# A hybrid decoder layer on eight cores: LC quarters between evictions, four pairs of table buffers, sample states turned in the front, past rows turned later, x tiles loaded during the mix, w_up in runs of 256 columns

## The chip, the cores and the metric

The kernel runs as one program on all eight cores of one Trainium2 chip. Each core computes one prompt sequence (2048 tokens) and 16 of the 128 short sample sequences (8 tokens each), 2176 tokens in all, with the whole set of weights. Nothing is exchanged between cores. The metric is the device time of the slowest core in microseconds. A core has TensorE (PE), VectorE (DVE), ScalarE (ACT), GpSimd (POOL) and SyncE (SP); POOL and SP also issue the DMAs here, POOL those that convert f32 to bf16 on the way.

## The reference

With D_MODEL 1024, one layer:

```
mod = silu(c) @ w_ada + b_ada            # shift, scale, gate for the mixer; the same for the FFN
h   = rms_norm(x) * (1 + scale_m) + shift_m
z   = h @ w_in                           # [S5 input 512 | u 512 | v 512 | gate_a 1024 | gate_b 1024]
y5, h_last = s5_scan(s5_u, h0, ...)      # 32 groups x 64 complex states, 16 channels each
za  = gelu(y5) @ w_s5_glu + b;  y_a = za[:1024] * sigmoid(za[1024:])
yg, v = gmlp_gate(gelu(u), gelu(v), ...) # causal 128 x 128 mixing per chunk, 8 heads
x   = x + gate_m * ((sigmoid(g_a) * y_a + sigmoid(g_b) * (yg @ w_gm_out)) @ w_out)
h2  = rms_norm(x) * (1 + scale_f) + shift_f
up  = h2 @ w_up                          # 5632 columns, then a causal depthwise conv of width 3
x   = x + gate_f * ((gelu(conv_gate) * conv_val) @ w_down)
y   = rms_norm(x)
```

The S5 scan starts from a given complex state for the sample sequences and the convolution from two past rows. Final states, the last two up-projected rows and the normed v are returned too.

## The kernel before

Five stages follow each other, with a barrier of all engines between them; within a stage each engine runs its own list of instructions, written out by hand, and they meet at semaphores.

**Front** (`stage_front`). Tokens are handled in four blocks of 512 and a sample block of 128. `turn(b)` (L284) turns x tiles by matmuls with a diagonal that holds 1/rms (`dg`, written by `diag`, L585); each of its eight groups is one of three PSUM banks, evicted in turn by ACT (L394) and DVE (`evict`, L591) into hT. `proj(b)` (L311) multiplies hT with the S5 columns of w_in; ACT evicts that (`u_evict`, L400) into uT. Beside this the S5 matrices are made: `wp_group` on DVE (L523, L529), then `la_kc(i)` on PE (L237, L244), whose results ACT copies (`la`, L382) and DVE masks (`kc`, L543); `lc_group` on DVE (L558, L564) makes the output matrices LC. `factors` and `table_angle` (L457, L577) make the angles of rotation tables, ACT takes their sine (`table`, L387), SP stores them to DRAM (L172). Two buffers E serve the four quarters of the table, so a table angle waits for an earlier store. `row(j)` (L318, L416, L204) makes rows of the modulation for later stages: POOL loads w_ada columns into one buffer, PE multiplies, ACT copies, POOL adds the bias and stores. ACT's `stats` (L374, L378) is the sum of squares and root of one x tile. DVE's list after the blocks is: table_angle(0), lc_group(0), sample, table_angle(1), lc_group(1), and so on to lc_group(3).

**S5** (`stage_s5`). For pairs of heads n = 0 to 7, PE computes the states' input (`la`, L861), DVE rotates it by the table, scans (L1078), rotates back (L1060 to L1093), and PE forms the outputs (`y`, L907 and L913), which ACT passes through gelu (L996). The sample states arrive as rows and are turned by PE (L929), copied by ACT and multiplied by DVE (`states`, L1035 to L1042) inside pair 0. The past rows of the convolution come in four parts through one buffer `pst`; each is turned by PE (`past`, L884) and copied by ACT. PE's order is la(0), states, la(1), past(0), mod(4), la(2), past(1), y(0, 0 to 2), la(3), and so on. VectorE needs la(n) for pair n.

**Mix** (`stage_mix`). gMLP per tile of 128 tokens, then 40 items (column block m, token block b) of five matmul groups each, whose weights POOL loads (`load_mw`), while SP loads w_out and its gated version is made in eight pieces (L1528, L1406).

**Output** (`stage_out`). For 17 tiles: PE multiplies by w_out (L1615), DVE adds to x (L1657), ACT sums squares, DVE norms (L1675, L1679), PE turns back (L1624). SP loads x tiles into seven buffers and the modulation rows at the start of the stage, and stores x1. POOL loads the first four pieces of w_up (L1158, L1159) behind tiles 6, 8, 10 and 12.

**FFN** (`stage_ffn`). Part 0 has 22 units of gate and value columns (128 each) for 1024 tokens, part 1 the same for the rest and the samples. A unit's weights sit in one of NW = 4 slots; slot n % 4 is loaded again when unit n - 4 is done:

```
def load_up(n):
    part, i = divmod(n - NW, 22)
    e.wait_ge(s_ps, n_up[("up", part, i, "v" if part == 0 else "s")])
    K.load_wu(e, n)
```

POOL issues these, and eight pieces of w_down (704 KB) behind units 2 to 9, ahead of its products aT (L1762). L1858 is the up matmul, L1851 its sample part, L1870 the down matmul.

## Time and profile before

| | |
|---|---|
| median of 3 runs | 1216.62 us (1213.63, 1216.62, 1255.02) |
| profiled execution | 1216.94 us, span of the slowest core (core 2) 1215.4 us |
| spans of the cores | 1188.6 to 1215.4 us; granted clock 0.928 to 0.938 |
| busy share of the span | PE 86%, PEld 46%, DVE 63%, ACT 41%, POOL 28% |
| stages on core 2, from its first instruction | front 0 to 195.7, S5 to 313.8, mix to 606.9, output to 691.7, FFN to the end |
| longest waits of PE | barrier before S5 25.1, past rows 17.4, w_ada 15.6, hr 10.9, w_up 10.0 |
| PE waits for w_up, FFN part 0, cores 0 to 7 | 5.2, 3.8, 10.0, 5.6, 6.3, 4.4, 1.7, 4.9 us |
| DMA issues, median to landing | w_up 256 KB 5.8 us, w_down 704 KB 23.7, x 512 KB 8.5, table store 512 KB 2.8, table load 6.3 |

The share of busy time is a mean over stages with different limits; a stage is read by which wait ends last in it. Times of rows are microseconds from the start of the span.

### The profile page before, as it was taken

The page shows a single profiled execution, that of the slowest core. Times are in us where ns is not written, and L with a number is a line of the kernel's source. Part 1 is how long each engine was busy: PE and PEld are TensorE (multiplying, and loading weights), DVE is VectorE, ACT ScalarE, POOL GpSimd, SP SyncE. Part 2 cuts the span into 40 slices and gives each one's busy share as a digit, 9 for nine tenths or more (in the row PEclk, how much of TensorE's full clock was granted, in tenths as well). Part 3 has the DMA queues.
Part 4 walks back from the last instruction along what each step waited for, and adds up shares of the span by engine and source line. Part 5 has one row for each costly group of instructions (what it writes and reads, how often), then busy time and mean ns, then how long its engine had stood idle before and what let it go on. Part 6 is the DMA issues. An engine that isn't in the chain of part 4 may idle for free. (4 is left out here: it accounts for less than half of the span.)

```text
span 1215.4 us, 18949 instructions; the slowest of 8 cores (1188.6 to 1215.4 us)
## 1 busy us (share of the span) xinstructions
PE 1043.8 (86%) x6448; PEld 559.1 (46%) x6544; DVE 765.1 (63%) x1228; ACT 495.6 (41%) x729; POOL 342.0 (28%) x315
## 2 busy tenths in 40 slices
PE   2698743399799989999989699889999999997997
PEld 2576522144556544444444344334444455554443
DVE  5644576879466545555569577557532899997332
ACT  2643431055444434454445354334411555553111
POOL 3000010221410021111002267546322655642222
PEclk9898885578899989999999899999999999999999
DMA  9953256745730073544089999998333866640222
GB/s 156 209 155 54 38 142 139 158 73 104 80 59 1 2 70 40 74 66 48 1 288 251 221 136 132 136 106 82 36 113 112 122 69 64 65 49 17 79 110 98
DMA packets 179499, 120.23 MB, mean 99 GB/s; under 512 B 126404, under 2 KB 163044, under 8 KB 179340
## 3 DMA queue, kind: packets, MB, share of 16 engines
q0 software_dynamic: 148336, 52.47, 40.6%
q1 hardware_dynamic: 31068, 66.53, 17.6%
q8 instruction: 54, 0.88, 0.3%
q14 instruction: 41, 0.34, 0.1%
HBM read 147.28 MB, written 23.61 MB: 141 GB/s over the span
## 5 line engine op out<-in xcount | busy, mean ns | idle before, releaser
L1858 PE MATMUL pp<-hT,gy_region 128*128 128x512 bf16 (+1 forms) x1374 | 309.8, 381 | 13.6 <-DMA gy_region<-w_up 10.0
L1858 PEld LDWEIGHTS pp<-hT,gy_region 128*128 128x128 bf16 x1408 | 136.3, 98 | 178.3 <-issue 19.2
L1870 PE MATMUL pp<-wdn,aT 128*128 128x512 bf16 x733 | 160.8, 379 | 3.2 <-DVEq L2044 2.4
L1762 POOL TENSOR_TENSOR aT<-Cg,Cv 128x1024 bf16<-128x1024 f32 (+1 forms) x44 | 103.3, 2347 | 72.4 <-DVE Cv L1974 40.1
L1870 PEld LDWEIGHTS pp<-wdn,aT 128*128 128x128 bf16 x748 | 73.1, 98 | 90.3 <-issue 2.5
L1158 POOL DMA_DIRECT2D gy_region<-w_up x44 | 41.1, 934 | 166.7 <-DVE xtB L1657 101.3
L1774 POOL TENSOR_TENSOR x1t<-x1t,yt 128x512 f32<-128x512 f32 x34 | 43.0, 1266 | 131.2 <-DVE yt L2011 131.2
L1922 ACT ACTIVATE junk<-x1t 128x1024 bf16<-128x1024 f32 x17 | 18.0, 1056 | 146.2 <-POOL x1t L1774 146.2
L1511 DVE SCALAR_TENSOR_TENSOR tB<-tB,tZ 128x512 f32<-128x512 f32 (+1 forms) x40 | 24.4, 611 | 79.1 <-ACT tZ L1397 79.1
L1895 ACT ACTIVATE Cv<-pp,bcv,wc 128x1024 f32<-128x1024 f32 (+1 forms) x44 | 52.7, 1198 | 52.6 <-PE pp L1858 52.4
L1895 ACT ACTIVATE Cg<-pp,bcv,wc 128x1024 f32<-128x1024 f32 (+1 forms) x44 | 52.8, 1201 | 49.5 <-PE pp L1858 49.4
L1329 PE MATMUL pp<-hT,wga 128*128 128x512 bf16 (+1 forms) x315 | 66.3, 352 | 4.8 <-DMA wyb<-w_gm_out 4.4
L1344 PE MATMUL pp<-hT,wgb 128*128 128x512 bf16 (+1 forms) x313 | 64.5, 346 | 0.4
L1615 PE MATMUL pp<-wo_gated,mergedT 128*128 128x512 bf16 x249 | 58.2, 384 | 2.1 <-PEq L1222 1.6
L2011 DVE TENSOR_TENSOR yt<-pp,gf_bc 128x512 f32<-128x512 f32 x34 | 23.4, 688 | 55.1 <-PE pp L1870 52.7
L1911 ACT ACTIVATE Cg<-Cg 128x1024 f32<-128x1024 f32 (+1 forms) x44 | 46.2, 1049 | 21.7 <-DVE Cg L1974 20.4
L861 PE MATMUL pp<-uT,LA 32*128 32x272 bf16 x256 | 26.9, 389 | 29.9 <-PEq L46 25.1
L1965 DVE SCALAR_TENSOR_TENSOR Cg<-pp,wc,Cg 128x1023 f32<-128x1023 f32 x22 | 28.2, 1282 | 38.6 <-ACT Cg L1895 38.6
L1329 PEld LDWEIGHTS pp<-hT,wga 128*128 128x128 bf16 x320 | 29.1, 99 | 35.6 <-issue 6.2
L1393 ACT ACTIVATE tA<-pp 128x512 f32<-128x512 f32 (+1 forms) x40 | 21.3, 532 | 56.2 <-PE pp L1329 56.2
L1344 PEld LDWEIGHTS pp<-hT,wgb 128*128 128x128 bf16 x320 | 29.0, 98 | 30.2
L284 PE MATMUL pp<-dg,xt 128*128 128x128 f32 x256 | 34.9, 296 | 5.9 <-DVE dg L585 5.9
(326 smaller groups left out, 1884.7 us busy)
## 6 DMA issues: line engine op xcount, KB each, us to landing
gy_region<-w_up POOLq DMA_DIRECT2D x88, 256.0 KB, 5.8
xt<-x SPq DMA_DIRECT2D x17, 512.0 KB, 8.5
xtB<-x SPq DMA_DIRECT2D x17, 512.0 KB, 8.0
x_scratch<-xtB SPq DMA_DIRECT2D x17, 512.0 KB, 9.7
x1t<-x_scratch SPq DMA_DIRECT2D x17, 512.0 KB, 3.2
y<-x1t SPq DMA_DIRECT2D x17, 512.0 KB, 2.6
wad<-w_ada POOLq DMA_DIRECT2D x8, 1024.0 KB, 12.7
wdn<-w_down POOLq DMA_DIRECT2D x8, 704.0 KB, 23.7
```

What stands on the lines that cost most here:

```text
L284: ins = e.matmul(pb[g % 3][:, tt * 128:(tt + 1) * 128], xt[t % NX][:, k * 128:(k + 1) * 128], dg[t % NX][:], start=True, stop=True)
L1158: e.dma_start(out=K.wu[n % K.NW][:, :, 0, :], in_=cw(K.wup[:, i * 128:(i + 1) * 128])).then_inc(K.s_wu[n % K.NW], 16)
L1329: ins = e.matmul(pb[0][:, 0:tn], wga[r][:, k, :], hT[:, k, t0:t0 + tn], start=(k == 0), stop=(k == 7))
L1344: ins = e.matmul(pb[1][:, 0:tn], wgb[r][:, k, :], hT[:, k, t0:t0 + tn], start=(k == 0), stop=(k == 7))
L1615: ins = e.matmul(pb[2 * (t % 2) + h], mergedT[:, k, t * 128:(t + 1) * 128], w[:, k, h * 512:(h + 1) * 512], start=(k == 0), stop=(k == 7))
L1762: e.tensor_tensor(aT[:, i, 0:m], Cg[n % 2][:, 0:m], Cv[n % 2][:, 0:m], ALU.mult).then_inc(s_at, 1)
L1774: e.tensor_tensor(x1t[m % 2][:, sl], x1t[m % 2][:, sl], yt[:, sl], ALU.add).then_inc(s_yr, 1)
L1858: ins = e.matmul(ps[:, c0:c0 + n_], W[:, k, half, :], h2T[:, k, t0 + c0:t0 + c0 + n_], start=(k == 0), stop=(k == 7))
L1870: ins = e.matmul(ps[:, h * 512:(h + 1) * 512], aT[:, kc, loc:loc + 128], wdn[:, kc, h * 512:(h + 1) * 512], start=(kc == 0), stop=(kc == 21))
L1895: e.activation(C[:, 0:m], pp[at[un] % 4][:, halo:halo + m], AF.Identity, bias=bcv[:, c:c + 1], scale=wc[:, c, 2:3]).then_inc(s_tap, 1)
L1911: e.activation(Cg[n % 2][:, 0:m], Cg[n % 2][:, 0:m], AF.Gelu_apprx_tanh).then_inc(s_ge, 1)
L1965: e.scalar_tensor_tensor(C[:, 1:NA], ps[:, 0:NA - 1], wc[:, c, 1:2], C[:, 1:NA], ALU.mult, ALU.add).then_inc(s_t1, 1)
```

## The change

Six edits in one. In the front: LC groups 0 to 2 are cut in quarters that DVE does between the evictions of blocks 0 to 2, table quarter 0 stands so in block 3; table quarters 1 to 3 use x tiles 1 to 6 as buffers, which are free after turn 3; w_p group 2 goes ahead of the modulation and group 3 behind block 1; ACT's statistics stand between the u evictions; each row product stands one block earlier; the diagonals have four buffers; the sample states are loaded, turned and multiplied here. In S5: the state steps go, and each past part is turned later. In the mix: SP loads the first four x tiles and two modulation rows of the output stage, which gets eleven x buffers. In the FFN: w_up in two slots of 256 + 256 columns.

```
@@ stage_front: SP
                 for t in range(NX):
                     e.dma_start(out=xt[t][:], in_=K.x[t * 128:(t + 1) * 128, :]).then_inc(s_x[t], 16)
+                for h in range(2):
+                    e.dma_start(out=stn[h][0:16, :], in_=K.sre[:, h * 1024:(h + 1) * 1024]).then_inc(s_st, 16)
+                    e.dma_start(out=stn[h][16:32, :], in_=K.sim[:, h * 1024:(h + 1) * 1024]).then_inc(s_st, 16)
@@ buffers
-        dg = [mk("dg%d" % i, [128, 128]) for i in range(NX)]
+        dg = [mk("dg%d" % i, [128, 128]) for i in range(4)]
+        ktmp = E[1][:, 0:512].rearrange("p (q c) -> p q c", q=4)
+        EB = [E] + [[xt[2 * i + 1], xt[2 * i + 2]] for i in range(3)]
+        stn = [E[i][0:32, :] for i in range(2)]
@@ PE
-                        if q == 0 and 1 <= b <= 3:
-                            e.wait_ge(s_rev, b)
+                        if q == 0 and b < 4:
+                            e.wait_ge(s_rev, b + 1)
+                        if b == 0 and q == 1:
+                            e.wait_ge(s_sT, 1)
+                def states_turn():
+                    e.wait_ge(s_st, 64)
+                    for pr in range(16):
+                        ins = e.transpose(pb[7][:, pr * 32:(pr + 1) * 32], stn[pr // 8][:, (pr % 8) * 128:(pr % 8 + 1) * 128], ident[0:32, 0:32])
+                    ins.then_inc(s_tst, 1)
                 turn(0)
+                states_turn()
                 la_kc(2)
                 la_kc(3)
+                row(0)
                 turn(1)
                 proj(0)
-                row(0, 0)
+                row(1)
                 la_kc(4)
                 la_kc(5)
                 turn(2)
                 proj(1)
-                row(1, 1)
+                row(2)
...
                 proj(2)
-                row(2, 2)
+                row(3)
                 turn_sample()
                 proj(3)
                 proj(4)
-                row(3, 4)
@@ ACT
-                def u_evict(b):
+                def u_evict(b, tiles=()):
                     for q in range(4):
+                        stats(tiles[q:q + 1])
                         e.wait_ge(s_ups, 4 * b + q + 1)
                 evict(0)
+                e.wait_ge(s_tst, 1)
+                e.copy(K.sT[:].rearrange("p a r n -> p (a r n)"), pb[7]).then_inc(s_sT, 1)
                 la(2)
                 la(3)
+                row(0)
                 evict(1)
-                u_evict(0)
-                row(0)
-                stats(range(8, 12))
+                u_evict(0, range(8, 12))
+                row(1)
...
                 table(0)
                 u_evict(3)
+                table(1)
                 u_evict(4)
-                table(1)
-                row(3)
@@ DVE
+                def lc_quarter(jg, i):
+                    if i < 2:        # two of the four products
+                        for k in (2 * i, 2 * i + 1):
+                            e.tensor_tensor(wv[k], p2(A_, 2 * jg + 1), w2(C_[:]), ALU.mult).then_inc(s_v, 1)
+                        return
+                    ri = i - 2       # then one pair of halves of LC
+                    for gi in range(2):
+                        e.tensor_tensor(K.LC[sl, 2 * jg:2 * jg + 2, ri, :, gi * 16:(gi + 1) * 16], wv[2 * ri][sl], wv[2 * ri + 1][sl], ALU.subtract).then_inc(s_v, 1)
...
-                        if qq:
-                            e.wait_ge(s_to[ti], 16 * qq)
+                        if qq and ti == 0:
+                            e.wait_ge(s_tr, 32)
-                def evict(b):
+                def evict(b, quarter, group):
                     for k in range(1, 8, 2):
+                        if k > 1:
+                            quarter(group, k // 2 - 1)
                         g = 8 * b + k
                         e.wait_ge(s_tr, g + 1)
                         e.tensor_scalar(hT[:, k, b * 512:(b + 1) * 512], pb[g % 3], ...).then_inc(s_evd, 1)
+                    quarter(group, 3)
 the order after the change:
   kc(1); wp_group(2); modulation; diag 0-3; evict(0, LC 0); kc(2), kc(3); diag 4-7; evict(1, LC 1);
   wp_group(3); states; diag 8-11; kc(4), kc(5); evict(2, LC 2); factors; diag 12-15; kc(6), kc(7);
   evict(3, table 0); diag(16); table_angle(1); sample; table_angle(2); lc_group(3); table_angle(3)
@@ stage_s5: PE (ACT in the same order)
                 la(0)
-                e.wait_ge(s_st, 32)
-                ... the turn of the states
                 la(1)
-                past(0)
+                la(2)
                 mod(4)
-                la(2)
-                past(1)
                 y(0, range(3))
                 la(3)
+                past(0)
                 y(0, range(3, 8))
                 mod(5)
                 la(4)
                 fin_rows(0)
-                past(2)
+                past(1)
...
                 fin_rows(1)
-                past(3)
+                past(2)
...
                 fin_rows(2)
+                past(3)
@@ stage_s5: SP
-                    if n in (3, 4, 6):
-                        b = {3: 1, 4: 2, 6: 3}[n]
-                        e.wait_ge(s_tps, {1: 2, 2: 3, 3: 5}[b])
+                    if n in (4, 5, 7):
+                        b = {4: 1, 5: 2, 7: 3}[n]
+                        e.wait_ge(s_tps, 2 * b - 1)
                         past_in(b)
@@ stage_mix: SP, behind the last w_out load
+            e.wait_ge(s_yg, 17)
+            for t in range(3):
+                e.dma_start(out=K.x_p[t][:], in_=K.x[t * 128:(t + 1) * 128, :]).then_inc(K.s_xp[t], 16)
+            e.wait_ge(s_wos, 7)
+            e.wait_ge(s_wo, 7)
+            e.dma_start(out=K.gs_p[:], in_=K.modrow[0:1, 2048 + 2 * D:2048 + 3 * D].to_broadcast([128, D])).then_inc(K.s_obc, 16)
...          (the same for sh_p and x tile 3 behind the eighth piece)
@@ w_up
-    K.NW = 4
+    K.NW = 2
+    def load_wu(e, d):
+        i = d % 11
+        e.dma_start(out=K.wu[d % K.NW][:, :, 0, :], in_=cw(K.wup[:, i * 256:(i + 1) * 256])).then_inc(K.s_wu[d % K.NW], 16)
+        e.dma_start(out=K.wu[d % K.NW][:, :, 1, :], in_=cw(K.wup[:, DFF + i * 256:DFF + (i + 1) * 256])).then_inc(K.s_wu[d % K.NW], 16)
@@ stage_out: POOL
-                    e.wait_ge(s_x1, 2 * (6 + 2 * n) + 2)
+                    e.wait_ge(s_x1, 2 * (6 + 4 * n) + 2)
@@ stage_ffn: POOL
-                def load_up(n):
-                    part, i = divmod(n - NW, 22)
+                def load_up(d):
+                    part, i = divmod(2 * (d - NW) + 1, 22)
                 for i in range(22):
-                    load_up(i + NW)
-                    if 2 <= i < 10:
-                        load_wdn(i - 2)
+                    if i % 2:
+                        load_up(i // 2 + NW)
+                    if i % 2 == 0 and 2 <= i < 18:
+                        load_wdn(i // 2 - 1)
                     mult(0, i)
```

## Rows read from the trace of the kernel before

**Rows 1.** The page: TensorE's busy share in 40 equal slices, in tenths.

```profile
PE 2698743399799989999989699889999999997997
```

**Rows 2.** Busy time by stretch: stretch, length, PE, PEld, DVE, ACT, POOL, PEclk, DMA, GB/s.

```profile
150.00:195.70 45.70, 14.50 (x89) 7.77 (x88) 37.13 (x46) 14.65 (x19) 5.35 (x6) 0.72 0.41 118
195.70:250.00 54.30, 26.08 (x207) 15.67 (x208) 34.37 (x56) 7.31 (x8) 8.98 (x9) 0.50 0.74 149
...
720.00:760.00 40.00, 39.84 (x184) 18.10 (x186) 30.16 (x24) 19.18 (x18) 30.29 (x24) 1.00 1.25 129
760.00:800.00 40.00, 31.13 (x139) 13.39 (x140) 23.26 (x19) 15.15 (x14) 20.43 (x15) 1.00 1.34 137
```

**Rows 3.** VectorE in order of time, front: start, duration, what, idle before and its releaser.

```profile
52.86 0.44 DVE L508 TENSOR_TENSOR modT<-pp,bg 128x272 f32<-128x272 f32 x1 [3.96 <-PE pp L227]
...
164.10 1.23 DVE L457 TENSOR_TENSOR E<-F 128x1024 f32<-128x1024 f32 x1 [5.73 <-DMA scr_tab<-E]
...
169.93 3.85 DVE L564 TENSOR_TENSOR LC<-wvt 64x512 bf16<-64x512 f32 x4
...
184.05 2.55 DVE L457 TENSOR_TENSOR E<-F 128x1024 f32<-128x1024 f32 x2
...
188.79 0.69 DVE L558 TENSOR_TENSOR wvt<-APr,CTr 128x512 f32<-128x512 f32 x1
...
191.20 2.91 DVE L564 TENSOR_TENSOR LC<-wvt 64x512 bf16<-64x512 f32 x4
```

**Rows 4.** TensorE in order of time, the front and the start of S5.

```profile
94.60 1.51 PE L237 MATMUL pp<-ident,gy_region 128*128 128x128 f32 x8 [4.62 <-ACT LA L382]
...
167.41 3.23 PE L318 MATMUL pp<-wad,cT 128*17 128x512 bf16 x8 [5.66 <-DMA wad<-w_ada]
195.75 3.81 PE L861 MATMUL pp<-uT,LA 32*128 32x272 bf16 x32 [25.11 <-PEq L46]
```

**Rows 5.** An eviction on VectorE, and the starts of two tiles' statistics on ScalarE.

```profile
59.83 0.81 DVE L591 TENSOR_SCALAR hT<-pp,modT 128x512 bf16<-128x512 f32 x1 [0.98 <-PE pp L284]
...
87.75 1.05 ACT L374 ACTIVATE junk<-xt 128x1024 bf16<-128x1024 f32 x1
...
89.19 1.04 ACT L374 ACTIVATE junk<-xt 128x1024 bf16<-128x1024 f32 x1
```

**Rows 6.** S5 stage, VectorE and TensorE in order of time.

```profile
205.94 0.42 DVE L1035 TENSOR_TENSOR G_pair<-sT,s5small 128x256 f32<-128x256 f32 x1 [3.37 <-ACT sT L984]
...
249.76 1.22 DVE L1060 TENSOR_TENSOR P_pair<-pp,E 128x1024 f32<-128x1024 f32 x1 [10.59 <-PE pp L861]
...
240.50 1.35 PE L884 MATMUL pp<-ident,past_gy 32*128 32x32 f32 x11 [17.39 <-DMA past_gy<-scv]
```

**Rows 7.** Output stage, TensorE's first matmuls and VectorE's additions to x.

```profile
606.94 10.52 PE L1615 MATMUL pp<-wo_gated,mergedT 128*128 128x512 bf16 x47 [1.61 <-PEq L1222]
...
611.57 1.29 DVE L1657 TENSOR_TENSOR xtB<-pp,xtB 128x512 f32<-128x512 f32 x2 [4.54 <-DMA xtB<-x]
...
620.71 1.28 DVE L1657 TENSOR_TENSOR xtB<-pp,xtB 128x512 f32<-128x512 f32 x2
...
630.19 1.28 DVE L1657 TENSOR_TENSOR xtB<-pp,xtB 128x512 f32<-128x512 f32 x2
...
634.32 1.28 DVE L1657 TENSOR_TENSOR xtB<-pp,xtB 128x512 f32<-128x512 f32 x2
```

**Rows 8.** Waits, TensorE for w_up: us in total, times, longest.

```profile
PE pp L1858 <- DMA gy_region<-w_up: 10.0, 5, 2.7
```

**Rows 9.** From issue to landing by line: w_up (L1158), w_ada (L198), past rows (L772).

```profile
DMA to landing us min/median/max: 4.2/4.6/24.8
...
DMA to landing us min/median/max: 10.6/11.3/13.6
...
DMA to landing us min/median/max: 2.6/9.1/10.6
```

**Rows 10.** A row sum on GpSimd in the front.

```profile
171.57 1.66 POOL L204 TENSOR_TENSOR mod_row<-mod_row,bada_row 17x512 f32<-17x512 f32 x1 [16.58 <-ACT mod_row L416]
```

More of the change, by code:

```diff
@@ L430, in _ @@
                 evict(2)
-                u_evict(1)
-                row(1)
-                stats(range(12, 16))
+                u_evict(1, range(12, 16))
+                row(2)
                 la(6)
@@ new lines, in lc_group, with table_quarter @@
+                def lc_group(jg):
+                    for i in range(4):
+                        lc_quarter(jg, i)
+                def table_quarter(qq, i):
+                    ti = i % 2
+                    f16 = F[:, 0, 4 * qq:4 * qq + 4, :].unsqueeze(3).to_broadcast([128, 4, 16, 16])
+                    f1 = F[:, 1 + ti, 4 * qq:4 * qq + 4, :].unsqueeze(2).to_broadcast([128, 4, 16, 16])
+                    if i < 2:
+                        if qq and ti == 0:
+                            e.wait_ge(s_tr, 32)
+                        tt(EB[qq][ti][:].rearrange("p (a b c) -> p a b c", b=16, c=16), f16, f1, ALU.add)
+                    else:
+                        e.wait_ge(s_v, n - 1 + ti)
+                        e.scalar_tensor_tensor(EB[qq][ti][:], EB[qq][ti][:], 1.0, EB[qq][ti][:], ALU.is_ge, ALU.subtract).then_inc(s_ta, 1)
@@ L552, in lc_group, with table_angle, states @@
+                def table_angle(qq):
+                    for i in range(4):
+                        table_quarter(qq, i)
+                def states():
                     nonlocal n
                     e.wait_ge(s_v, n)
-                    if jg == 0:
-                        e.wait_ge(s_lcz, 1)
-                        e.wait_ge(s_CT, 10)
-                    for i, (A_, C_) in enumerate(((APr, CTr), (APi, CTi), (APr, nCTi), (APi, CTr))):
-                        e.tensor_tensor(wv[i], p2(A_, 2 * jg + 1), w2(C_[:]), ALU.mult).then_inc(s_v, 1)
@@ new lines, in states, with a8 @@
+                    e.wait_ge(s_sT, 1)
+                    t1, t2, t3, t4 = (wvt[:, i * 256:(i + 1) * 256].rearrange("p (a n) -> p a n", n=16) for i in range(4))
+                    def a8(i):
+                        return K.small[:, i, :].unsqueeze(2).to_broadcast([128, 16, 16])
+                    e.tensor_tensor(t1, K.sT[:, :, 0, :], a8(2), ALU.mult).then_inc(s_v, 1)
+                    e.tensor_tensor(t2, K.sT[:, :, 1, :], a8(1), ALU.mult).then_inc(s_v, 1)
+                    e.tensor_tensor(t3, K.sT[:, :, 1, :], a8(2), ALU.mult).then_inc(s_v, 1)
@@ L990, in fin_rows, with y @@
                     turned(stp[:, q * 512:(q + 1) * 512], pb[7][0:32, :])
-                def y(q):
-                    for j in range(8):
+                def y(q, js=range(8)):
+                    for j in js:
                         e.wait_ge(s_yps, 8 * q + j + 1)
@@ L996, in y @@
                         e.activation(out, pb[y_bank(q, j)][:, 0:NCH], AF.Gelu_apprx_tanh).then_inc(s_y, 1)
-                turned(sT[:].rearrange("p a r n -> p (a r n)"), pb[7])
+                mod(4)
+                y(0, range(3))
                 past(0)
-                mod(4)
-                past(1)
-                y(0)
+                y(0, range(3, 8))
                 mod(5)
                 fin_rows(0)
-                past(2)
+                past(1)
                 y(1)
@@ L1007, in _ @@
                 fin_rows(1)
-                past(3)
+                past(2)
                 y(2)
@@ L1011, in _ @@
                 fin_rows(2)
+                past(3)
                 y(3)
@@ L1561, in stage_out @@
         eps = mk("eps_b", [128, 1])
-        s_bc = [K.sem("o_mod_bc_in%d" % i) for i in range(2)]
-        s_x = [K.sem("o_x_slot%d" % i) for i in range(NX)]
+        s_bc = [K.s_obc, K.sem("o_mod_bc_in1")]
+        s_x = K.s_xp + [K.sem("o_x_slot%d" % i) for i in range(4, NX)]
         s_st = [K.sem("o_store_slot%d" % i) for i in range(NX)]
@@ L1795, in _ @@
                 for i in range(22):
[L1796 to L1797 removed]
+                    if i % 2 and 11 + i // 2 + NW < 22:
+                        load_up(11 + i // 2 + NW)
                     if i:
```

175 lines of the change are left out of this document (76 added, 99 removed).

## The prediction

> **What bounds the kernel now.** I read the list of cores, then the page's busy table and slices: TensorE is busy 86% of the span, so most stages are its own, and the slices where its digit drops are the places to look [rows 1]. They are the front's last 45 us, the first half of the S5 stage, and short holes at the start of the output stage and inside the FFN. The busy time by stretch says the same in numbers [rows 2]: from 150 to 195.7 us TensorE works 14.5 of 45.7 us, VectorE 37.1; from 195.7 to 250 TensorE works 26.1 of 54.3 at a granted clock of 0.50.
>
> **Front.** The order of time on VectorE [rows 3] shows its tail: after the last turn (ends 142.5) come four table angles and four LC groups and the sample rows, and only then, at 194.1, may the stage end. The second table waits 5.73 us for its buffer's store. TensorE ended its last row product at 170.6 and then waits 25.1 us for the barrier [rows 4]. Earlier, VectorE idles 0.98 us between two evictions of a turn [rows 5], because two groups of a turn take 1.79 us. TensorE's own holes in the blocks are waits for LA, which ScalarE copies only after four tiles of statistics (4.62 us in block 1, the like in block 2), and for the diagonals behind KC [rows 4].
>
> **S5.** VectorE is the stage's chain; it stands still 3.37 us for the turned states, works 2.1 us on them, and later 10.59 us for TensorE, which itself stood 17.39 us for the past rows [rows 6]: their load is issued at 229.7, after a bias load, and lands 10 us later, and LA 3 and the first y products are queued behind that turn.
>
> **Output stage.** VectorE first waits 4.54 us for x [rows 7], then for a modulation row. **FFN.** TensorE waits for w_up in five places, 10.0 us in all [rows 8].
>
> **The change, part by part** (profiled execution: 1216.94 us, span 1215.4, so 1.5 outside; the median of the runs is 1216.62, the same thing).
>
> *w_p group 2 ahead of the modulation.* VectorE idled 3.96 us there for TensorE [rows 3]. The group has the shape of an LC group, four products in 2.4 us and four halves in 2.9, 5.3 in all; the 1.3 us of range reduction leave the same place. So the modulation moves by 0.2 us, and 5.3 us leave block 1.
>
> *LC quarters between evictions.* One quarter is two products of 0.60 us or two halves of 0.73 [rows 3]: 1.2 to 1.5 us in a hole of 0.98. Each turn's last eviction moves by about 1.1 us and a last quarter of 1.5 follows it. The turn itself isn't slowed: it has three banks, and a group waits only for the eviction three groups back. What is late instead is the KC behind it, by about 1 us. Off the tail come three groups of 5.3 us, two of which took 6.3.
>
> *Statistics between the u evictions.* A tile costs 1.44 us [rows 5] and now stands ahead of each u eviction; I let TensorE slip 0.5 us for it. But LA is copied when it is ready, so both waits, 9.6 us, nearly go. Late next are the KCs on VectorE: in block 1 it does quarter 1.5, w_p group 3 5.3, states 2.1 and diagonals 1.9 first. Walking the queues with these durations I get turn 2 from 96.4 (was 100.5) to 104.5 (110.2, it started at a low clock), turn 3 from 121 to 129 (was 133.5 to 141.6): 12 us gained. In block 2 the factors (8.7) keep VectorE until 118.4 and are the bound.
>
> *States and rows.* Sixteen small transposes cost TensorE 1.0 us and ScalarE 0.6 us; the four added loads on the SP queue stand behind eight x tiles and before tile 8, which waits for turn 0 at 63 anyway: 2 us of issue, hidden. Each w_ada row is now wanted one block earlier. Such a load lands in 11.3 us [rows 9]: the first, issued at 53.2, is wanted at 70; the second is issued at about 75.4 and wanted at 87.5, 1 us to spare; nothing, and up to 3 us if it is late. Row 3 leaves the end (it waited 5.66 us there [rows 4]). Halved diagonals cost nothing: their turn is over when they are written.
>
> *The tail.* Table 0 goes between the evictions of turn 3 (1.14 in a hole of 0.98). From the last eviction (130.5): 1.2, diagonal 0.5, table 1 4.8, to 137.3; then the sample product waits for TensorE, which does projection 2, row 3 and the sample turn in the 10 us after turn 3: 139.2. Sample 2.6, table 2 4.8, LC 5.3, table 3 4.8: 157. Then half a sine (1.15) and a store of 2.8: 161, where before VectorE's 194.1 came last. **Front: 33 us less** (26 to 38).
>
> What speaks against it: GpSimd's four row sums now meet VectorE at work. Before, the four LC halves beside one took 3.85 us, elsewhere 2.91 [rows 3, 10]: about 1 us each; three of the four sums already met such work, so I add nothing, and 3 us for the range. The Trainium skill's page SBUF — State Buffer, section Who interferes with whom, has the rule: a VectorE instruction with two SBUF inputs contends with a GpSimd instruction that reads SBUF, and the later one blocks fully. By that rule all four sums of 1.26 us would be paid, 5 us; the trace agrees with the mechanism and shows three paid already.
>
> *S5.* First pair: 3.37 + 2.1 = 5.5 us gone. The past rows are turned after LA 3, when the load (10.6 us at most [rows 9]) is long in, so the 10.59 us stall shrinks to some tenths: 10.3. One past turn (1.35 us at the low clock [rows 6]) goes between the last state rows and the last y products: +1. Past 1 is now issued when table buffer 3 is free, about 9 us before it is wanted; 1 us late would still hide behind VectorE's chain. **S5: 15 less** (11 to 17).
>
> *Output.* Tiles 0 to 3 and both rows are there. TensorE ends tile 2 at 617.5, where VectorE can take it instead of 620.71; tile 4 comes at 625.9 instead of 630.19, after which both engines run 4.13 us per tile as before [rows 7]. The prefetch runs 549 to 585 beside one last weight load of the mix with 20 us to spare: hidden. **4.3 less** (2 to 7.5).
>
> *w_up.* The same bytes in half as many loads with packets twice as long. A slot is refilled two units (13.8 us) before use instead of three (20.7). GpSimd issues half as often: nothing, it wasn't late. While w_down flowed, 0.52 + 0.72 MB were asked for per 6.91 us, 180 GB/s, and 129 to 137 came [rows 2]: with that backlog loads took up to 24.8 us to land, against a median of 4.6 [rows 9], and it cost the 10 us. Now 1.05 + 0.72 MB are asked per 13.8 us, 128 GB/s. That is just below what came. The nearest row for a load of 1 MB is w_ada's, 11.3 us, 13.6 at most [rows 9]: in time, with little over. I take 7 of the 10 us as gained; ends +10 (waits grow) and -10. On the page DMA: Bandwidth & Descriptors, section Specifications, the Trainium skill puts the shortest transfer at line rate at 512 B, which the new w_up packets just reach. Its fit (section Anatomy of one DMA) gives 3.2 us for 512 KB, an estimate by which no load would be late and all 10 us come back; the trace's median of 4.6 us for 256 KB is already over it. The slowest core after may be one with less to gain here (core 4 waits 6.3 us): **6 less**.
>
> Nothing else is touched: mix, w_down products and the end keep their times. Sum: 33 + 15 + 4.3 + 6 = 58.3; 1216.9 - 58.3 = **1158.6 us**.
>
> **Rivals.**
> 1. *The blocks don't tighten.* KC, diagonals and row loads hold TensorE as before and only the tail's 16 to 18 us of LC, 5.7 of waiting and a table's 3.6 go, less 6 that quarters and states cost: front 20. For it: each block is one chain through both engines, and my walk leaves VectorE no slack in two of them. 1216.9 - 20 - 25.3 = 1171.6.
> 2. *S5 finds another stall.* LA 3 or LA 4 come late, since y products now stand before both and the clock is 0.50 there; my walk leaves 1 us spare for LA 4. Only the 5.5 us go: 1168.
> 3. *Slower: w_up too late.* Place: units 4 to 19 of FFN part 0, eight double loads. If they all land like the worst before, after 24.8 us, each makes TensorE wait 11 us, 88 in all: 1158.6 + 6 + 88 = 1253. It decides the sign from a mean landing of 13.8 + 52/8 = 20.3 us. Against: the asked rate falls from 180 to 128 GB/s. A milder form, 2 to 5 us each, gives 1181 to 1205.
> 4. *A moved piece isn't hidden in the new place*, prefetch beside the mix or row 1 late: a few us, inside the range.
>
> **Chances.** Forecast 0.66, its own range 1149 to 1168; rival 1 0.14; rival 2 0.09; the milder form of 3 0.08, half of it above 1192; 3 in full 0.03. The low end adds the upper ends of the terms (-4 front, -2 S5, -4 FFN): 1148. The high end takes in rivals 1 and 2 and stops short of 3: 1178. What a measurement tells from no change is about 2%, 24 us: below 1192 faster, above 1241 slower. Faster 0.93, same 0.04, slower 0.03.
>
> **What would show it.** S5's first LA at 162 to 166 us instead of 195.7; no buffer wait of a table angle; LA waits of TensorE under 2 us each; P of pair 3 within 1 us of pair 2's end; S5 101 to 108 us from its first LA to the mix's first v product, 118.7 before; the first residual right behind its product; w_up landing under 13 us with fewer and shorter waits. It would be wrong if the front ends after 175, if the past wait reappears under another name, or if w_up waits exceed 10 us.

## The result and the profile after

The changed kernel takes **1162.33 us** (median of four runs, 1158.21 to 1164.58). Its ratio to the kernel before is **0.956** (95% interval 0.951 to 0.962): 4.4% faster. In a second series on another chip the unedited kernel gave 1161.88 us, ratio 0.952 (0.949 to 0.955). The forecast was 1158.6 us, 3.7 us lower. In some executions the cores of one die show a lower granted clock and take longer; ratios leave these out, so that a median may stand above what its ratio says.

The first three lines are the page's head and two rows of its slices, the last three the landing times at its end.

```profile
span 1163.0 us, 18966 instructions; the slowest of 8 cores (1146.6 to 1163.0 us)
...
PE   2499936888999989999999799999999999997996
...
PEclk9889965678999989999999799999999999998998
...
gy_region<-w_up POOLq DMA_DIRECT2D x44, 512.0 KB, 7.6
...
wad<-w_ada POOLq DMA_DIRECT2D x8, 1024.0 KB, 14.5
wdn<-w_down POOLq DMA_DIRECT2D x8, 704.0 KB, 8.6
```

The three slices at 3 and 4 around the end of the front [rows 1] are one at 3 and one at 6 now. Two holes stay that the change doesn't touch: slice 15, in the mix, and slice 23, where the FFN starts; the clock digit falls in both.

The page shows one core, and the slowest core is another one now (core 1, before core 2). So I took from the order of time of every core when TensorE starts each stage. Medians of the eight cores of the profiled execution, in us; S5 is counted from its first LA product to the mix's first u product. That is 4 to 5 us later than the mix's very first product, the v product that the prediction counted to; counted to that one, S5 went from 119.4 to 103.9 us. Medians of stages don't add up exactly to the median of the spans:

| | before | after | gain | forecast |
|---|---|---|---|---|
| front: S5's first LA at | 194.8 | 166.8 | 28.0 | 33 |
| S5 | 123.8 | 108.8 | 15.0 | 15 |
| mix | 287.3 (281.7 to 290.4) | 284.2 (281.5 to 289.7) | 3.1 | 0 |
| output stage | 84.0 (80.9 to 85.0) | 79.9 (all cores) | 4.1 | 4.3 |
| FFN | 519.3 | 513.2 | 6.1 | 6 |
| span, median core | 1208.8 | 1151.7 | 57.1 | 58.3 |
| span, slowest core | 1215.4 | 1163.0 | 52.4 | 58.3 |

Two things are off: the front by 5 us, and the slowest core by another 5, since it now stands 11.3 us above the median core, before 6.6. On core 1 the mix takes 5.5 us and S5 3.8 us more than at the median, which is most of it. But that is one execution: in the four of the changed kernel the slowest core (1, 3, 1 and 3) stood 3.5 to 11.3 us above the median one.

**The front.** VectorE of core 1, in order of time (start, length, engine, line, output<-input; in brackets the idle time before it and what ended it):

```profile
50.99 0.69 DVE L559 TENSOR_TENSOR KC<-pp,bm 128x512 bf16<-128x512 f32 x1 [5.71 <-PE pp L250]
...
56.93 0.44 DVE L524 TENSOR_TENSOR modT<-pp,bg 128x272 f32<-128x272 f32 x1
...
105.42 0.81 DVE L643 TENSOR_SCALAR hT<-pp,modT 128x512 bf16<-128x512 f32 x1 [1.10 <-PE pp L290]
...
107.34 0.81 DVE L643 TENSOR_SCALAR hT<-pp,modT 128x512 bf16<-128x512 f32 x1
...
143.36 0.69 DVE L726 TENSOR_TENSOR wvt<-pp,modT 128x512 f32<-128x512 f32 x1 [2.47 <-PE pp L298]
...
158.88 2.35 DVE L603 SCALAR_TENSOR_TENSOR xt<-xt 128x1024 f32<-128x1024 f32 x2
167.04 0.10 DVE L1073 MEMSET HS<- 128x8 bf16 x2 [5.81 <-PEq L46]
174.27 1.22 DVE L1084 TENSOR_TENSOR P_pair<-pp,E 128x1024 f32<-128x1024 f32 x1 [7.14 <-DMA E<-scr_tab]
...
184.83 1.22 DVE L1084 TENSOR_TENSOR P_pair<-pp,E 128x1024 f32<-128x1024 f32 x1 [0.31 <-DVE fin_p L1113]
```

No table waits for its buffer any more, and evictions of a turn stand 1.93 us apart, a little more than before [rows 5], with a quarter of LC between them and no idle time. But VectorE idles 5.71 us ahead of KC 1, the modulation comes at 56.9, and after VectorE's last table (158.88 + 2.3) the next stage starts only 5.8 us later. In S5 the 3.37 us and 10.59 us stalls [rows 6] are gone: all pairs but the first follow at 0.31 us, on every core. TensorE on the same core has no LA wait left in the blocks (4.62 us before [rows 4]; one of 3.75 us stays at 45.5 us, ahead of the modulation):

```profile
100.39 1.04 PE L243 MATMUL pp<-ident,gy_region 128*128 128x128 f32 x8
101.50 2.02 PE L250 MATMUL pp<-CP,gy_region 128*128 128x128 f32 x16
103.36 7.31 PE L290 MATMUL pp<-dg,xt 128*128 128x128 f32 x64
```

In the FFN no core waits for w_up (1.7 to 10.0 us before; 10.0 on core 2 [rows 8]).

### The profile page after: what moved, and what is told of

Same layout as the page of the kernel before. It is cut to its first block and busy times, and to the rows that moved or that the text cites. A ratio compares the mean times of both kernels' runs of the same rounds, so it can differ in the third digit from the quotient of the medians.

```text
span 1163.0 us, 18966 instructions; the slowest of 8 cores (1146.6 to 1163.0 us)
## 1 busy us (share of the span) xinstructions
PE 1048.0 (90%) x6544; PEld 558.9 (48%) x6544; DVE 764.0 (66%) x1228; ACT 498.0 (43%) x729; POOL 301.5 (26%) x271
## 3 DMA queue, kind: packets, MB, share of 16 engines
q0 software_dynamic: 102576, 52.47, 35.6%
## 5 line engine op out<-in xcount | busy, mean ns | idle before, releaser
L1904 PE MATMUL pp<-wdn,aT 128*128 128x512 bf16 x748 | 163.5, 382 | 2.3 <-DVEq L2078 2.3
L1186 POOL DMA_DIRECT2D gy_region<-w_up x22 | 20.5, 933 | 127.0 <-DVE xtB L1690 92.1
L2050 DVE RECIPROCAL rs_all<-rs_all 128x1 f32<-128x1 f32 x17 | 2.8, 164 | 57.2 <-ACT rs_all L1958 57.2
```

The lines of the kernel that those rows point to most:

```text
L1904: ins = e.matmul(ps[:, h * 512:(h + 1) * 512], aT[:, kc, loc:loc + 128], wdn[:, kc, h * 512:(h + 1) * 512], start=(kc == 0), stop=(kc == 21))
```

## The experiments

Each changes the changed kernel; the "first LA" is S5's, as the median of the eight cores, beside 166.8 us of the changed kernel.

### w_up in single units (e1)

```diff
-    K.NW = 2                                  # two slots of 256 columns
+    K.NW = 4                                  # four slots of 128 columns
-                    if i % 2:
-                        load_up(i // 2 + NW)
+                    load_up(i + NW)
```

> The changed kernel with w_up loaded as before, one 128-column unit per load into four slots, but the eight w_down pieces kept at every second unit. It parts the two halves of the w_up change: runs twice as long, and half the bytes asked for at a time. Theory A (the rate asked for was the cause: 0.52 + 0.36 MB per 6.9 us is 128 GB/s, as in the changed kernel): no wait of TensorE for w_up over 1 us, FFN 511 to 514 us on every core, the total within 3 us of the changed kernel's 1162. Theory B (the short runs were the cause): the waits come back, 4 to 10 us in all, FFN 517 to 523, total 1166 to 1172.

Ratio 0.954 (0.951 to 0.957), 1163.66 us; no wait for w_up on any core; FFN 513.0 us at the median. Theory A. The longer runs buy room, not time: the software queue's share is 41.3% with short runs and 35.6% with long ones, and no wait for that queue is left on TensorE.

### w_down asked for at every unit (e2)

```diff
-                    if i % 2 == 0 and 2 <= i < 18:
-                        load_wdn(i // 2 - 1)
+                    if 2 <= i < 10:
+                        load_wdn(i - 2)
```

> The changed kernel with its 256-column w_up loads, but the w_down pieces asked for as before, one in each of units 2 to 9: 180 GB/s asked for 55 us. Theory A (the rate asked for was the cause): the waits for w_up are back, and longer than before, since a slot is refilled only two units ahead: 10 to 20 us in all, FFN 520 to 533. Theory B (the short runs were the cause): the same bytes come faster in 512-byte runs, no wait over 1 us, w_down lands in under 15 us at the median, FFN 511 to 514.

Ratio 0.964 (0.961 to 0.967), 1175.81 us. w_down lands in 20.3 us at the median (8.6 in the changed kernel). The view of waits of TensorE, core 4 (total us, times, longest):

```profile
PE pp L1892 <- DMA gy_region<-w_up: 10.2, 3, 3.5
```

Waits of 4.9 to 10.2 us on all cores, less than the 10 to 20 I expected; FFN 521.3 us at the median, 8 more. Short runs with w_down at every unit, the kernel before, took 519.3. With e1 this settles it: of the two halves of the edit, spacing the w_down pieces is the whole gain.

### w_p group 2 cut in two around the modulation (e4)

```diff
+                wp_group(2, 0)          # its four products
                 kc(1)
-                wp_group(2)
                 modulation()
...
                 for t in range(4):
                     diag(t)
+                wp_group(2, 1)          # its four halves
```

> The changed kernel with w_p group 2 cut in two: its four products (2.4 us) stand right behind KC 0, where VectorE idles 4 to 7 us for TensorE, and its four halves (2.9 us) behind the modulation and the diagonals of block 0. My theory (the group's 5.3 us stood between KC 1 and the modulation, and the idle time was ahead of KC 1): the modulation starts within 0.5 us of the end of the last w_ada product or 1.5 us after KC 1, at 52 to 54.5 us on every core (53.6 to 59.2 in the changed kernel, median 56.5), turn 0 starts 2 to 3 us earlier at the median, and the front's end with it: S5's first LA at 163 to 166 in place of 166.7 at the median, total 1157 to 1161. Rival (block 0 is bound further on, by the evictions or KC 2, and takes the gain back): the modulation moves, the front's end doesn't, total 1162.

Ratio 0.951 (0.948 to 0.954). The modulation starts at 53.6 us at the median (56.5), the first LA at 162.9. Core 1, VectorE:

```profile
49.88 0.69 DVE L538 TENSOR_TENSOR wvt<-APi,pastT 128x512 f32<-128x512 f32 x1
52.78 0.69 DVE L562 TENSOR_TENSOR KC<-pp,bm 128x512 bf16<-128x512 f32 x1 [2.22 <-PE pp L250]
54.48 0.44 DVE L524 TENSOR_TENSOR modT<-pp,bg 128x272 f32<-128x272 f32 x1 [1.01 <-PE pp L233]
```

The theory holds for the front: 3.9 us. The ratio can't be told from those of the changed kernel (0.956 and 0.952): the mix took 285.8 us at the median, 1.6 more than in its first series and as much as in its second (e0).

### The tail in another order (e5)

```diff
                 table_angle(1)
+                table_angle(2)
                 sample()
-                table_angle(2)
-                lc_group(3)
                 table_angle(3)
+                lc_group(3)
```

> The changed kernel with the last four jobs of VectorE in the order table 2, sample rows, table 3, LC 3 (it was sample rows, table 2, LC 3, table 3). My theory (VectorE stood 2.47 us for the sample turn, and after its own end the stage still waits 5.8 us for the last table's sine and store): table 2 fills the wait and LC 3 lies beside the sine and store, so 2 to 2.5 us and some 4 us go: S5's first LA at 159 to 162 in place of 166.7 at the median, total 1155 to 1158. Rival (TensorE's last projection or ScalarE's queue of u evictions and sines ends the stage): the first LA comes no earlier than 164.

Ratio 0.953 (0.948 to 0.958), first LA at 164.3: a gain of 2.5 us where I expected about 6, and the rival's reason (ScalarE's queue) is the right one. Core 2, ScalarE, and behind it VectorE:

```profile
155.47 0.27 ACT L417 CAST uT<-pp 128x128 bf16<-128x128 f32 x1 [0.18 <-PE pp L319]
155.63 4.26 ACT L403 ACTIVATE xt<-xt,nhalf 128x1024 f32<-128x1024 f32 x4
```

```profile
143.48 3.42 DVE L603 SCALAR_TENSOR_TENSOR xt<-xt 128x1024 f32<-128x1024 f32 x2
...
156.55 2.91 DVE L585 TENSOR_TENSOR LC<-wvt 64x512 bf16<-64x512 f32 x4
...
165.15 0.10 DVE L1073 MEMSET HS<- 128x8 bf16 x2 [5.69 <-PEq L46]
```

LC 3 covers the last sine, but four sines now stand in a row behind the last u eviction, and the stage is still 5.7 us behind VectorE's end (159.5).

### LC groups back in the tail (e6)

```diff
-                evict(0, lc_quarter, 0)
+                evict(0, lambda *a: None, 0)       # the same in blocks 1 and 2
...
                 table_angle(2)
+                lc_group(0)
+                lc_group(1)
+                lc_group(2)
                 lc_group(3)
```

> The changed kernel with LC groups 0 to 2 whole again behind the last turn (sample rows, table 2, LC 0 to 3, table 3) and nothing between the evictions of blocks 0 to 2. It adds 15.9 us of VectorE to the tail and takes the quarters out of the blocks, which cost 1.1 us ahead of each turn's last eviction and 1.5 behind it. My theory (blocks 1 and 2 are partly VectorE's chain, partly TensorE's): the last turn starts 3 to 7 us earlier than with the quarters and S5's first LA comes 9 to 13 us later than in the changed kernel, at 175 to 180 (median of the cores; 166.8 there), total 1170 to 1176. Rival 1 of the prediction (quarters only shift work, the blocks take the time back): first LA within 5 us of the changed kernel's.

Ratio 0.966 (0.963 to 0.968), 1176.39 us, first LA at 179.3: 12.5 us later. The last turn starts at 121.2 us at the median instead of 125.9. So the quarters cost the blocks 4.7 us and take 15.9 off the tail. Rival 1 falls.

### Two table buffers (e8)

```diff
-        EB = [E] + [[xt[2 * i + 1], xt[2 * i + 2]] for i in range(3)]
+        EB = [E] * 4
-                        if qq and ti == 0:
-                            e.wait_ge(s_tr, 32)
+                        if qq:
+                            e.wait_ge(s_to[ti], 16 * qq)
```

> The changed kernel with one pair of table buffers for all four tables, each table waiting for the store of the one before; the order of the work is the changed one. My theory (four pairs are needed more than before, since table 1 now stands 5 us behind the last eviction while ScalarE takes table 0's sines only behind the u rows and modulation row 3): table 1 waits 10 to 14 us for its buffer, table 2 some 2 to 5 more, and S5's first LA comes 12 to 17 us later, at 179 to 184. Rival (table 0 is early enough for its store to be gone when table 1 wants the buffer, and the four pairs bought nothing): no wait over 1 us, first LA as in the changed kernel.

Ratio 0.961 (0.958 to 0.965), 1173.41 us, first LA at 178.4, 11.6 us later. The view of waits, VectorE of core 1 up to 185 us (total, times, longest):

```profile
DVE E L473 <- DMA scr_tab<-E: 14.2, 3, 12.2
```

The four pairs are needed, a little less than I worked out.

### Statistics in a row again (e9)

```diff
-                u_evict(0, range(8, 12))
+                u_evict(0)
                 row(1)
+                stats(range(8, 12))                # the same for blocks 2 and 3
```

> The changed kernel with ScalarE's statistics of four x tiles in a row again, behind the u evictions and the modulation row and ahead of the LA copies, and no longer one between two u evictions. Theory A (TensorE stood for these LA copies): it waits 4 to 5 us for LA in blocks 1 and 2 each, and S5's first LA comes 5 to 9 us later, at 172 to 176 (median of the cores). Theory B (blocks 1 and 2 are VectorE's chain in the changed kernel, and the LA waits were cover for it): the waits are back in the trace, but the first LA comes less than 3 us later.

Ratio 0.964 (0.960 to 0.968), 1176.92 us, first LA at 175.3, 8.5 us later: theory A. TensorE of core 1 up to 185 us:

```profile
PE pp L243 <- ACT LA L398: 9.0, 2, 4.9
```

9.0 us of waits on this core, 9.5 to 9.6 on the other seven, cost 8.5. The blocks are TensorE's chain here. Taken one at a time, e6, e8 and e9 cost 32.6 us together, more than the 28 that the whole front gained: the parts lean on each other.

### Past rows where they were (e7)

```diff
                 la(1)
+                past(0)
+                mod(4)
                 la(2)
-                mod(4)
+                past(1)
                 y(0, range(3))
                 la(3)
-                past(0)                            # loads and copies moved alike
```

> The changed kernel with the past rows in the S5 stage loaded, turned and copied where they were before: row 0 behind LA 1, row 1 behind LA 2 and ahead of the first y products. The states stay in the front. My theory (TensorE's queue stood for the load of past 1, and LA 3 and the y products behind it): the 10 us wait of VectorE ahead of the fourth pair is back, the stage from its first LA to the mix's first product is 8 to 11 us longer than in the changed kernel (median 108.8), total 1170 to 1173. Rival (the wait was tied to the states, their turn and their six sums, and the load is earlier without them): the stage is less than 4 us longer.

Ratio 0.959 (0.956 to 0.962), 1169.86 us. The stage takes 116.0 us at the median, 7.2 more, a little under the 8 to 11 I expected, and up to 122.1 on the slow cores. Core 1:

```profile
PE pp L931 <- DMA past_gy<-scv: 18.1, 1, 18.1
```

VectorE's wait ahead of its fourth pair is back with 6.1 to 12.7 us on the eight cores. The rest of the 15 us, 7.8, I put down to the states and what else left the stage; no run takes these back.

### Three repairs in one (e10)

```diff
+                        for qq, ti in sines[q:q + 1]:
+                            table(qq, (ti,))       # in u_evict, behind each copy
...
-                u_evict(3)
-                table(1)
+                u_evict(3, (), ((1, 0), (1, 1), (2, 0), (2, 1)))
                 u_evict(4)
-                table(2)
                 table(3)
```

That beside the edits of e4 and e5.

> The changed kernel with three repairs: w_p group 2 cut in two around the modulation (it gave 3.9 us at the front's end), the tail in the order table 2, sample rows, table 3, LC 3 (it gave 2.5 us, where ScalarE with four sines in a row, 4.3 us, came last), and ScalarE's sines of tables 1 and 2 taken one at a time between the u evictions of block 3, so that only table 3's two are left at the end. My theory: the gains add and the sines' 2.2 us come to them: S5's first LA at 158 to 161 (median of the cores; 166.8 in the changed kernel), total 1151 to 1157, ratio to the kernel before 0.943 to 0.949. Rival (something after the front gives the gain back, as the loads of the mix's second set of weights, for which TensorE waits 1.6 to 3.9 us at about 400): first LA earlier by 6 us but total 1158 or more.

Ratio 0.951 (0.947 to 0.956), first LA at 158.2: 8.6 us earlier, as expected. On core 2 the next stage starts 2.08 us behind VectorE's end (5.83 in the changed kernel). But the FFN starts only 2.3 us earlier at the median, at 636.8 us (639.1), or 5.3 earlier at the mean of the cores, and the ratio is no better than that of e4 and misses the 0.943 to 0.949 I expected. It went as the rival says, in part. The mix takes 287.0 us (284.2, and 285.8 in the second series). TensorE of core 0 of this kernel, then core 2 of the changed kernel, at the mix's third set of weights:

```profile
397.14 2.97 PE L1371 MATMUL pp<-hT,wga 128*128 128x512 bf16 x8 [2.20 <-DMA wyb<-w_gm_out]
399.91 1.67 PE L1376 MATMUL pp<-gy_region,wz 128*128 128x512 bf16 x4
401.42 1.03 PE L1381 MATMUL pp<-gy_region,wz 128*128 128x512 bf16 x4
```

```profile
397.75 1.89 PE L1367 MATMUL pp<-hT,wga 128*128 128x512 bf16 x8 [1.66 <-DMA wyb<-w_gm_out]
399.47 1.03 PE L1372 MATMUL pp<-gy_region,wz 128*128 128x512 bf16 x4
```

After the wait of 2.20 us eight products take 2.97 us and four take 1.67; after the one of 1.66 they take 1.89 and 1.03. The busy time by stretch says the same: granted clock 0.92 from 398 to 418 us on the first (a mean of stretches at 2.4 and at 1.2 GHz), 1.00 from 402 to 422 on the second.

### One wait for each weight tile of the mix (e12)

```diff
-                if n == FIRST_OF[m]:
-                    e.wait_ge(K.s_mw[r], 80 * (m // 2 + 1))    # all five tiles
+                def loaded(j):
+                    if n == FIRST_OF[m]:
+                        e.wait_ge(K.s_mw[r][j], 16 * (m // 2 + 1))
+                loaded(0)                                       # wga; loaded(1) ahead of wz2, and so on
```

That beside the three repairs, with the tiles loaded in the order of their use.

> The changed kernel with the three repairs of the front and one in the mix: the five weight tiles of a column block get a semaphore each and are loaded in the order in which TensorE wants them, and it waits for each where it is used, not for all five ahead of the first. My theory (the front's 8.6 us were partly given back in the mix, where TensorE stood 1.6 to 3.9 us for the third set of weights and, after waits of 2.2 us or more, ran some us at a lower granted clock): the wait falls under 0.5 us on every core, the mix takes 279 to 283 us (median of the cores; 287.0 with the three repairs alone, 284.2 in the changed kernel), total 1150 to 1155. Rival (the clock falls for another reason, or the load of the first tile is no earlier than that of the last): the mix stays at 284 to 287.

**1148.03 us, ratio 0.942 (0.939 to 0.945)**: by the medians 1.2% faster than the changed kernel beside it. The total is 2 us below the 1150 to 1155 I expected. The mix takes 281.4 us at the median (279.8 to 283.3), and the output stage starts at 546.8 us, 12.4 earlier than in the changed kernel. In its four executions the spans of the cores lie within 6.6 to 11.0 us, in the eight of the changed kernel within 10.3 to 17.0. The edit alone, without the repairs of the front, wasn't run. On core 0 TensorE at the same place:

```profile
395.07 1.89 PE L1374 MATMUL pp<-hT,wga 128*128 128x512 bf16 x8
...
399.00 1.89 PE L1392 MATMUL pp<-hT,wgb 128*128 128x512 bf16 x8 [0.32 <-DMA wgb<-w_in]
```

On two cores a wait of 0.9 and 1.2 us for wgb is left, more than the 0.5 I expected; the clock stays at 1.00 after both.

### No prefetch of x (e13)

```diff
-            for t in range(3):                      # in the mix
-                e.dma_start(out=K.x_p[t][:], ...)
+                for t in range(2):                  # in the output stage, as before
+                    e.dma_start(out=xt[t][:], ...)
```

> The changed kernel with x tiles 0 to 3 and the two modulation rows loaded at the start of the output stage as before (x 0 and 1, the rows, then x 2 on), not in the mix; the eleven x buffers stay. My theory (the stage's first waits were for these loads): the stage from its first product to the FFN's is 84 to 85 us on the median core (79.9 in the changed kernel), total 4 to 5 us longer, the mix unchanged within its spread. Rival (the larger ring is what freed the stage): 79.9 to 81.

Ratio 0.956 (0.952 to 0.959), 1166.04 us, 4 us more than the same kernel with the prefetch. The output stage takes 80.3 to 85.7 us, median 82.1; 2.2 more at the median, 5.8 on the core that ended last. The median is below the 84 to 85 I expected. Neither theory had the spread: without the prefetch four cores take 80.3 to 80.7 us and four 83.5 to 85.7, and on these four VectorE waits 4.2 to 5.1 us for x. Core 7, which ended last:

```profile
DVE x_early L1685 <- DMA x_early<-x: 5.6, 2, 5.1
```

### The changed kernel again (e0)

> The changed kernel once more, unedited, on the chip of the three runs beside it, so that gains of a few us can be told from the spread. Expected: total 1158 to 1165, modulation at 56 to 58 us and S5's first LA at 166 to 168 (medians of the cores), TensorE's wait for the mix's third set of weights 1.6 to 4 us depending on the core.

1161.88 us, first LA at 165.8, modulation at 56.5, waits for the third set of weights 1.6 to 4.3 us. That is the yardstick for the runs around it: the medians of a stage differ by 0.5 to 1.6 us between two runs of one kernel, most in the mix (284.2 and 285.8).

## Why the forecast was 3.7 us low

**The step that failed is the front's term.** It was to give 33 us and gave 28.0 at the median of the cores. Two of its items were wrong: the modulation, which was to move by 0.2 us and moved by 3.7, and the load of row 1, which was to have 1 us to spare ("up to 3 us if it is late") and came 2.2 to 4.6 us late on four cores.

That the total is only 3.7 us off is partly luck. The mix gave 3.1 us at the median that the sum had at nothing. And the rows were read on core 2, which gained 68.8 us itself (front 32.0, S5 14.0, mix 7.1, output 5.0, FFN 10.9), while from the slowest core before, core 2, to the slowest after, core 1, it is 52.4 (28.8, 10.0, -1.1, 5.0, 9.8). The sum lies between the two.

**Modulation: failed.** The prediction said that it moves by 0.2 us, since VectorE idled 3.96 us for TensorE just ahead of it [rows 3]. That was read on core 2, where it moved from 52.9 to 53.6. At the median it moved from 52.8 to 56.5. On core 5 of the kernel before the cover lay in another place:

```profile
51.92 0.69 DVE L543 TENSOR_TENSOR KC<-pp,bm 128x512 bf16<-128x512 f32 x1 [7.08 <-PE pp L244]
...
54.18 0.44 DVE L508 TENSOR_TENSOR modT<-pp,bg 128x272 f32<-128x272 f32 x1 [0.37 <-issue]
```

There the idle time ends with KC 1, behind ScalarE's LA copy, which queues behind statistics of x tiles that land late; 0.4 us were left behind KC 1 to hide 5.3 us in. KC 1 comes at 47.0 us on core 2 and at up to 52.3 on others. e4 gives 3.9 us back by using the right hole.

**End of the front: held on core 2.** The walk had VectorE's end at 157 and the stage's at 161. On core 2 VectorE ended at 158.1 and the first LA came at 163.8, inside the forecast's 162 to 166. Sine and store cost 4 us, as said; the start of the next stage takes 1.6 to 1.7 us more, as before [rows 3, 4]. e10 takes sine and store off the path and leaves 2.08.

**Quarters, statistics, buffers: held.** Each was taken back alone and cost 12.5, 8.5 and 11.6 us. Turn 2 started at 98.9 and turn 3 at 123.0 on core 2, where the walk had 96.4 and 121; where these 2 us went is open.

**Row 1's load: failed.** TensorE waited for it, at 94 to 96 us, 2.2, 4.6, 4.0 and 2.5 us on cores 1, 3, 4 and 7. Their first LA came at 167.0 to 170.8 us, that of the other four at 163.8 to 166.5. In the second series it was late again on four cores (0, 3, 5 and 7), by 1.7 to 3.4 us. No run takes this wait away, so its share of the 5 us is not shown.

**S5: the sum held, its terms didn't.** Past rows 7.2 us in place of 9.3 (e7), the rest 7.8 in place of 5.5, and 10.0 in all from the slowest core before to the slowest after. The load of table 0, 3.9 to 8.3 us across cores (4.3 to 5.3 before), is late next; the prediction named nothing there.

**GpSimd's row sums: held, nothing had to be added.** On core 2 two of the four stretched VectorE's work in the changed kernel, by 0.5 and 0.7 us; before, three did, by 0.5, 0.9 and 0.9. In e5 the row sum at 143.3 (1.38 us) meets two table steps, 3.42 us instead of 2.35. The Trainium skill's page SBUF — State Buffer, section Who interferes with whom, says that a port pair shared by VectorE and GpSimd is an exclusive lock; the 1.07 us added agree. In the changed kernel the same sum, on core 1 at 143.10 to 144.36, met the sample rows, which read PSUM, and cost nothing visible.

**Output stage: held** (4.1 at the median). Without the prefetch (e13) 2.2 of it go at the median, and 3.6 to 5.8 on the four cores where x is late; what the larger ring of buffers gives wasn't run by itself.

**w_up: the size held, half of the reason fell.** I leaned on both the rate asked for and the longer packets. e1 and e2 give all of it to the rate: 128 GB/s with short runs doesn't wait, 180 GB/s with long ones does. The Trainium skill's page DMA: Bandwidth & Descriptors, section Specifications, puts line rate at transfers of 512 B and more; the queue's share falls by 5.7 points with them, which agrees, but that would have brought nothing here by itself.

**The mix keeps its time: held for the range, not for a core.** It took 281.7 to 290.4 us before and 281.5 to 289.7 after, but on core 1 it went from 282.8 to 289.7 and on core 2, the one core I read, from 288.6 to 281.5. On the slowest core, before and after, it is 288.6 and 289.7. Three things make the spread: the wait for all five weight tiles, the clock behind that wait, and a fall of the clock at the mix's start. Busy time by stretch (columns as in rows 2), first core 1, then core 2, from the mix's first u product and from the third set of weights:

```profile
279.60:319.60 40.00, 37.02 (x376) 25.95 (x376) 24.18 (x79) 15.25 (x26) 9.10 (x14) 0.91 0.58 81
410.20:440.20 30.00, 30.00 (x147) 13.83 (x148) 12.96 (x20) 12.38 (x21) 1.41 (x3) 0.90 0.32 44
```

```profile
272.40:312.40 40.00, 37.15 (x395) 24.71 (x397) 25.59 (x82) 16.87 (x28) 9.72 (x15) 1.00 0.66 83
397.80:427.80 30.00, 30.00 (x160) 14.43 (x161) 13.28 (x21) 14.23 (x24) 6.33 (x9) 1.00 0.48 58
```

What a stretch loses to the clock is its length times what the granted clock lacks to 1. For the changed kernel, in us:

| core | mix | wait for weights | clock, first 40 us | clock, 30 us behind the wait | what is left |
|---|---|---|---|---|---|
| 0 | 287.5 | 2.8 | 3.4 | 1.7 | 279.6 |
| 1 | 289.7 | 3.8 | 3.4 | 3.0 | 279.5 |
| 2 | 281.5 | 1.7 | 0 | 0 | 279.9 |
| 3 | 281.7 | 1.7 | 0 | 0 | 280.0 |
| 4 | 284.6 | 1.6 | 3.6 | 0 | 279.4 |
| 5 | 283.5 | 1.8 | 1.7 | 0 | 280.0 |
| 6 | 283.7 | 2.2 | 0 | 1.7 | 279.8 |
| 7 | 287.3 | 2.6 | 3.4 | 1.7 | 279.6 |

What is left is 279.4 to 280.3 us on every core of all fourteen traces. The edit of e12 takes away the wait and the clock behind it: together 4.6 us at the mean of the cores in e10, 0.3 in e12. The fall at the start it doesn't touch; this cost 3.0 us in e10, 1.3 in e12 and 1.9 in the changed kernel. So of the 5.8 us by which e12's mix is shorter than e10's at the mean, 4.3 are the edit's and the rest is the clock at the start. Why the loads land later on some cores, and why the clock falls at the start on some, is open; cores 1, 4 and 7 also have the smaller DMA share in the first 60 us (0.88 to 0.94, against 0.95 to 1.01 on the others).

Of the rivals, 1 fell (e6). Of 2, a stall that replaces the old one, only the late table load is there, 2 to 4 us on three cores. 3 fell, though e2 shows its mechanism with 8 us. 4, a moved piece that isn't hidden, is what happened to w_p group 2 and to row 1's load.

## What to carry to other kernels

Before something is moved into an idle time, look on every core where that idle time lies in the queue: on one core it was behind an instruction, on the others ahead of it or on both sides. The metric is the slowest core, so a forecast from the core that was slowest before tells of another core's fate. And where several tiles share one semaphore, the first product waits for the last tile; one semaphore each, with the loads in the order of use, gave 1.2% together with the repairs of the front.

## What was unexpected in the hardware

A short wait costs TensorE more than itself. At the mix's third set of weights, in the thirteen traces in which TensorE waits for all five tiles (the kernel before, the changed kernel twice and ten variants), on eight cores each, the granted clock of the 20 us behind a wait of 1.3 to 1.9 us was 1.00 all 30 times. Behind the 74 waits of 1.95 to 5.5 us it was 0.85 to 0.93 in 63 cases and 1.00 in 11, the longest of these 3.9 us. Where it falls, that is 1.4 to 3 us of 20 more, at the lower of the two levels. So the length of the wait alone doesn't decide it.

Eight equal cores differ by 8 us in one stage, and nearly all of that is waits of a few us and the clock around them: without these the mix takes 279.4 to 280.3 us on each core of each kernel here.

An earlier front isn't wholly an earlier end. e10 started S5 7.8 us earlier than the changed kernel at the mean of the cores (8.6 at the median) and the FFN 5.3 (2.3). The mix was 2.3 us longer at the mean: 1.3 from the wait and the clock behind it, 1.0 from the clock at its start. Against the second series the wait is the same (4.6 and 4.4 with the clock behind it), and the start makes the difference (3.0 and 1.1). e12, with the wait gone, starts the FFN 12.3 us earlier at the median.
